# A decoder layer with two gated token mixers on eight cores: later query fetches, another bank for the bias transpose, spread masks, later merge transposes, and an early copy of the down weight

### What does this kernel compute?

```python
def token_mixer(u, ...):
    z = u @ w_in
    qa, ka, va, qn, kc, vc, ksl, vsl, kw, vw, g_nsa, g_merge = split(z)
    oa = banded_attention(rope(qa), rope(ka), va, 128, sinks)            # mixer A
    o_cmp, p_cmp = compressed_attention(qn, compress(kc), compress(vc))  # mixer B
    idx = select_blocks(p_cmp)                     # 16 blocks of 64 keys for each query
    o_slc = selected_attention(rope(qn), rope(ksl), vsl, idx)
    o_win = banded_attention(rope(qn), rope(kw), vw, 512, None)
    ob = gn[0] * o_cmp + gn[1] * o_slc + gn[2] * o_win
    y = sigmoid(gm[:, :, 0]) * (oa @ w_proj_a) + sigmoid(gm[:, :, 1]) * (ob @ w_proj_b)
    return y @ w_out

def reference(x, ...):
    h = layer_norm(ALPHA * x + token_mixer(x), ln1_g, ln1_b)
    f = (silu(h @ w_gate) * (h @ w_up)) @ w_down
    return layer_norm(ALPHA * h + f, ln2_g, ln2_b)
```

### What does the change do?

Five edits. (1) The fetch of a laid-out query block is queued in a list and issued at the next step, ahead of that step's stores. (2) The transpose of the selection bias goes to the upper end of bank 2 (compressed attention), no longer to bank 3, which the transposes of the outputs use. (3) In a row of mixer B the units that need a mask are spread between the others, so that selected and window units mix; the first and last unit of a branch are looked up in a table. (4) `c2_tr(t)` moves from the step of `c2_norm(t + 1)` to that of `c2_mm(t + 2)`. (5) In the merge of the first sequence the 22 blocks of the down weight are copied, with the cast, from device memory to device memory on GpSimd's queue; the first SwiGLU then loads them as bfloat16 on SyncE's queue.

```diff
+    def copy_wd(self, i):
+        if not i:
+            self.wb["wd"] = self.nc.dram_tensor("wd_b", list(self.dr["wd"].shape), BF16, kind="Internal").ap()
+            self.b_wb["wd"] = {}
+        b = self.b_wb["wd"][i] = Buf("wd")
+        self.s.dma("pool", (self.wb["wd"][:, i, :], self.dr["wd"][:, i, :]), writes=[b])
...
     def lay_out(self, place, src, bs, dst, b_dst):
         self.s.dma("sp", (self.qd[place], src), reads=[bs], writes=[self.b_qd[place]])
-        self.s.dma("sp", (dst, self.qd[place].rearrange("(j p) t -> p j t", j=4)), reads=[self.b_qd[place]],
-                   writes=[b_dst])
+        self.fetches.append(lambda: self.s.dma("sp", (dst, self.qd[place].rearrange("(j p) t -> p j t", j=4)),
+                                               reads=[self.b_qd[place]], writes=[b_dst]))
+
+    def fetch(self, keep=0):
+        while len(self.fetches) > keep:
+            self.fetches.pop(0)()
...
                 o, bo = self.rope_sum(t, bt)
+                self.fetch()
                 for h in range(2):
                     self.lay_out(8 * g + 2 * tc + h, o[h][:], bo[h], self.QaT[64 * g + 32 * h:64 * g + 32 * h + 32, :, ts_],
...
             self.cp(zq[h][:], self.banks[7][:], [self.b_bank[7]], [b_zq[h]], eng="act")
+            self.fetch()
             self.lay_out(16 + 8 * g + 2 * tc + h, zq[h][:], b_zq[h], self.Qn[64 * g + 32 * h:64 * g + 32 * h + 32, :, ts_],
...
-                if kt == 0:
+                if u == self.ends[(g, "s", qt)][0]:
                     self.force(("aug", g, qt))
...
                 def aug(qt=qt):
-                    tb = self.banks[B_TR][:].bitcast(BF16)
-                    self.tr(tb[0:96, 0:128], self.selb[:, 0:96], [self.b_selb], [self.b_bank[B_TR]])
+                    tb = self.banks[B_CMP][:].bitcast(BF16)
+                    self.tr(tb[0:96, 896:1024], self.selb[:, 0:96], [self.b_selb], [self.b_bank[B_CMP]])
...
-                        kt == k0 and h == 0, kt == qt and h == 3, [bpt, self.b_v[kt], self.b_one],
+                        u == first and h == 0, u == last and h == 3, [bpt, self.b_v[kt], self.b_one],
...
-                units += [(g, "s", qt, kt) for kt in range(qt + 1)]
-                units += [(g, "w", qt, kt) for kt in range(max(0, qt - 4), qt + 1)]
+                free = [(g, "s", qt, kt) for kt in range(qt)] + [(g, "w", qt, kt) for kt in range(max(0, qt - 3), qt)]
+                held = [(g, "s", qt, qt)] + ([(g, "w", qt, qt - 4)] if qt >= 4 else []) + [(g, "w", qt, qt)]
+                row, step = [], len(free) / len(held)
+                for i, u in enumerate(held):
+                    row += free[round(i * step):round((i + 1) * step)] + [u]
+                for kind in "sw":
+                    at = [i for i, u in enumerate(row) if u[1] == kind]
+                    self.ends[(g, kind, qt)] = (row[at[0]], row[at[-1]])
+                units += row
...
         for t in range(NT):
-            todo.append([(c2_mm, t)] + ([(c2_back, t - 1)] if t else []))
-            todo.append([(c2_norm, t)] + ([(c2_tr, t - 1)] if t else []))
-        todo += [[(c2_back, NT - 1)], [(c2_tr, NT - 1)]]
+            todo.append([(c2_mm, t)] + ([(c2_back, t - 1)] if t else []) + ([(c2_tr, t - 2)] if t > 1 else []))
+            todo.append([(c2_norm, t)])
+        todo += [[(c2_back, NT - 1), (c2_tr, NT - 2)], [(c2_tr, NT - 1)]]
...
             for fc in range(8):
+                i = 8 * tc + fc
+                if i < NHC and "wd" not in self.wb or i and len(self.b_wb["wd"]) == i < NHC:
+                    self.copy_wd(i)
                 c1(fc, tc)
```

More of the change, by code:

```diff
@@ L419, in body @@
         self.qd = self.nc.dram_tensor("qd", [48, 128, 512], BF16, kind="Internal").ap()
+        self.fetches = []
         self.b_qd = [Buf("qd%d" % i) for i in range(48)]
@@ L991, in aug @@
                 def aug(qt=qt):
-                    tb = self.banks[B_TR][:].bitcast(BF16)
-                    self.tr(tb[0:96, 0:128], self.selb[:, 0:96], [self.b_selb], [self.b_bank[B_TR]])
+                    tb = self.banks[B_CMP][:].bitcast(BF16)
+                    self.tr(tb[0:96, 896:1024], self.selb[:, 0:96], [self.b_selb], [self.b_bank[B_CMP]])
                     self.cp(Qr[64:96, :, qt * 128:(qt + 1) * 128],
-                            tb[64:96, 0:128].unsqueeze(1).to_broadcast([32, 4, 128]),
-                            [self.b_bank[B_TR], self.b_pad[g]], [b_aug[g][qt]])
+                            tb[64:96, 896:1024].unsqueeze(1).to_broadcast([32, 4, 128]),
+                            [self.b_bank[B_CMP], self.b_pad[g]], [b_aug[g][qt]])
                 self.defer(aug, 5, ("aug", g, qt))
@@ L1032, in pv_unit @@
             if kind == "s":
-                k0, vi, pv_i, tag = 0, 2 + g, B_SEL, "pvs"
+                vi, pv_i, tag = 2 + g, B_SEL, "pvs"
             else:
-                k0, vi, pv_i, tag = max(0, qt - 4), 4 + g, B_WIN, "pvw"
+                vi, pv_i, tag = 4 + g, B_WIN, "pvw"
+            first, last = self.ends[(g, kind, qt)]
             for h in range(4):
@@ L1038, in pv_unit @@
                         pt[:, j * 512 + h * 128:j * 512 + (h + 1) * 128], V[:, vi, kt, :],
-                        kt == k0 and h == 0, kt == qt and h == 3, [bpt, self.b_v[kt], self.b_one],
+                        u == first and h == 0, u == last and h == 3, [bpt, self.b_v[kt], self.b_one],
                         [self.b_bank[pv_i]], skip_group_check=True)
-            if kt == qt:
+            if u == last:
                 if kind == "s":
@@ L1045, in pv_unit @@
                     branch_done(g, qt, B_WIN, 8, 1)
+        self.ends = {}
         units = [(0, "c", 0, 0)]
@@ L1052, in mixer_b @@
                     units.append((nx // NT, "c", nx % NT, 0))
-                units += [(g, "s", qt, kt) for kt in range(qt + 1)]
-                units += [(g, "w", qt, kt) for kt in range(max(0, qt - 4), qt + 1)]
+                free = [(g, "s", qt, kt) for kt in range(qt)] + [(g, "w", qt, kt) for kt in range(max(0, qt - 3), qt)]
[6 more added lines that the diff above has]
+                    self.ends[(g, kind, qt)] = (row[at[0]], row[at[-1]])
+                if [u[1] for u in row].index("s") > 0 or row[-1][1] != "w":
+                    raise AssertionError
+                units += row
         for i in range(0, len(units), 2):
```

### Where does the old version spend its time?

How to read it: one execution, slowest core, us unless ns; L and a number is a source line. 1 busy time by engine, 2 the same in 40 slices (tenths; PEclk the granted TensorE clock), 3 DMA queues, 4 the chain that set the end, 5 groups by cost and what they waited for, 6 DMA issues and landing times.

```text
span 4828.6 us, 81987 instructions; the slowest of 8 cores (4763.4 to 4828.6 us)
## 1 busy us (share of the span) xinstructions
PE 4343.9 (90%) x26552; PEld 2127.8 (44%) x27000; DVE 2002.6 (41%) x4784; ACT 1746.8 (36%) x2187; POOL 989.6 (20%) x891
## 2 busy tenths in 40 slices
PE   6868899899987899999998789999998788999998
PEld 3434444344444444444444444444444444444443
DVE  2544454132465445422355444523136544542313
ACT  1368433111237843311125872321122685331111
POOL 4321122120342112101143111202024210210101
PEclk8999999999999999999999999999999999999887
DMA  8340236934232012335333002252432201124130
GB/s 146 125 105 2 56 103 151 230 95 127 82 98 66 2 62 79 121 124 140 83 100 126 2 24 74 71 171 79 148 95 84 90 2 54 70 96 153 66 92 35
DMA packets 225809, 438.16 MB, mean 91 GB/s; under 512 B 26864, under 2 KB 98928, under 8 KB 222192
## 3 DMA queue, kind: packets, MB, share of 16 engines
q1 hardware_dynamic: 189312, 380.01, 23.7%
q0 software_dynamic: 33008, 50.77, 7.2%
q10 hardware_dynamic: 3072, 2.10, 0.2%
HBM read 352.95 MB, written 124.31 MB: 99 GB/s over the span
## 4 chain that ended last, share of the span: by engine, by line
PE 70%; DMA 11%; ACT 8%; DVE 5%; issue 4%; SPq 1%; POOL 1%; DVEq 0%; POOLq 0%; ACTq 0%
PE bpair L317 24%; PE bpair L318 13%; PE bpair L315 8%; ACT pt L340 6%; DMA qd<-ro 5%; PE bpair L316 5%; PE bpair L307 4%; PE bpair L314 4%; PE bpair L302 3%; DMA qd<-zr 2%; PE bpair L308 2%; PE bpair L312 2%; DMA ffr<-wg 1%; PE bpair L335 1%; PE bpair L309 1%
## 5 line engine op out<-in xcount | busy, mean ns | idle before, releaser
L317 PE MATMUL bpair<-hT,ffr 128*128 128x512 bf16 x5512 | 1259.4, 389 | 28.1 <-DMA ffr<-wg 19.3
L340 ACT ACTIVATE pt<-bpair 128x1024 bf16<-128x1024 f32 (+1 forms) x1016 | 990.8, 1019 | 241.0 <-PE bpair L313 114.9
L317 PEld LDWEIGHTS bpair<-hT,ffr 128*128 128x128 bf16 x5632 | 558.4, 100 | 716.0 <-issue 148.8
L318 PE MATMUL bpair<-Wd,actf 128*128 128x512 bf16 x2756 | 635.4, 393 | 3.6
L344 DVE TENSOR_TENSOR actf<-sgt,bpair 128x512 bf16<-128x512 f32 x352 | 240.8, 688 | 950.6 <-PE bpair L317 928.5
L340 ACT ACTIVATE sgt<-bpair 128x512 f32<-128x512 f32 x352 | 207.9, 596 | 867.4 <-PE bpair L317 866.9
L302 PE MATMUL bpair<-xT,w 128*128 128x512 bf16 x1615 | 396.2, 398 | 101.2 <-DVE small L344 59.7
L315 PE MATMUL bpair<-xT,wgm 128*128 128x512 bf16 x1996 | 482.7, 382 | 3.5 <-issue 0.4
L318 PEld LDWEIGHTS bpair<-Wd,actf 128*128 128x128 bf16 x2816 | 282.8, 100 | 355.6 <-issue 100.4
L307 PE MATMUL bpair<-Qr,Ksl 128*128 128x512 bf16 x1088 | 341.6, 384 | 77.7 <-ACT pt L340 48.1
L344 POOL TENSOR_TENSOR sb_lnst<-sb_lnst,sb_mhalf 128x1 f32<-128x1 f32 x128 | 70.3, 549 | 1562.6 <-DVE sb_lnst L350 1562.6
(11 more groups left out here) (131 smaller groups left out, 4520.7 us busy)
## 6 DMA issues: line engine op xcount, KB each, us to landing
ffr<-wg_b SPq DMA_DIRECT2D x154, 256.0 KB, 3.1
ffr<-wu_b SPq DMA_DIRECT2D x154, 256.0 KB, 3.1
pre<-x SPq DMA_DIRECT2D x64, 512.0 KB, 3.5
hs<-pre SPq DMA_DIRECT2D x64, 512.0 KB, 2.6
H<-hs SPq DMA_DIRECT2D x64, 512.0 KB, 3.9
out<-H SPq DMA_DIRECT2D x64, 512.0 KB, 2.6
Wd<-wd_b SPq DMA_DIRECT2D x66, 256.0 KB, 4.4
xT<-xt POOLq DMA_DIRECT2D x16, 1024.0 KB, 15.2
```

The costliest lines, as they stand in the source:

```text
L317: "gu": lambda *a, **k: t.matmul(*a, **k),
L318: "dn": lambda *a, **k: t.matmul(*a, **k),
L340: return self.s.op("act", lambda: nc.scalar.activation(out=out, in_=in_, func=func, **kw), reads, writes, war)
```

### How long did it take before?

| | |
|---|---|
| median of 3 runs | 4913.55 us (4782.35 to 5346.75) |
| profiled execution, its time | 4829.63 us |
| its span, slowest core (others from 4763.4) | 4828.6 us |
| TensorE busy | 4343.9 us (90%) |
| VectorE, ScalarE, GpSimd busy | 2002.6, 1746.8, 989.6 us (41, 36, 20%) |
| chain that ended last | PE 70%, DMA 11%, ACT 8%, DVE 5%, issue 4% |
| of it: stores to the query scratch (`qd<-ro`, `qd<-zr`) | 5% and 2% |

### Did it help?

Run time went down by 2.4%.

The changed kernel takes 4670.67 us in the profiled execution, with a span of 4669.6 us on its slowest core (the others from 4655.8). The ratio of its time to that of the kernel before is 0.9761, 95% interval 0.9732 to 0.9789, so it is faster by 2.4%. The medians that stand with it, 4776.77 us over 4 runs (4670.67 to 4845.36) and 4848.8 us before, contain executions in which one half of the chip ran at a lower clock; the ratio and all that follows leave these out.

A forecast was written before the change was run, and what follows sets the result against it. TensorE was taken to fill most of the span, 4344 of 4829 us, the change acting on the other 485. Terms of 60, 10, 48, 30, 15 and 12 gave about 175 us off 4782 to 4829: 4640 us, 8 in 10 between 4550 and 4770.

The forecast's parts named there:

- Mixer A: Query layout through SyncE's queue: fetching one step later was to save 60 us of TensorE waits and 10 us by clock.
- The clock term: In mixer A's query layout: 10 us more from a better TensorE clock.
- Merge: Merge transposes wait 53.6 us for the cast; two steps behind it they find it done, saving 48 us.
- Mixer B: Selection bias transposes wait 62.7 us for the shared bank's copy: 30 us saved, and 15 us for masks no longer clustered.
- Down weight: First SwiGLU pass waits 19.3 us for its weights; less traffic there was to save 12 us.
- The danger that was named: 22 copies holding GpSimd's queue 20 us each delay SwiGLU's first pass some 200 us, ending near 4930; slower had 0.05.

### Why the total came out in the predicted range and the merge did not gain

**Main cause.** The kernel gained 2.4% because mixer A and mixer B lost 93.6 and 66.2 us over four sequences, and the merge gave 64.1 us of that back. The gain in mixer A is the late fetch: with that edit alone in the kernel before, the time fell to 0.9768 of it, as much as with all five edits (0.9761). Most of the gain in mixer B is the new bank of the bias transpose: with that edit alone undone the stage took 1078.5 us instead of 1033.4. The loss is the later step of the merge transposes: with that edit alone undone the kernel took 4596.88 us instead of 4670.67.

**The total.** Forecast were 4640 us, between 4550 and 4770, and a gain of some 175 us; measured were 4670.67 us and 99 us between equal cores (4765.6 to 4666.3). Direction and range held, but in part by luck. The merge came out 112 us worse than its forecast (a loss of 64.1 for a gain of 48); that the total still came within 31 us is owed to mixer A and mixer B, which gave 24 and 21 us more than forecast (93.6 for 70, 66.2 for 45), and to where the sum starts: 175 us off 4782 to 4829 is 4607 to 4654, and from the fastest execution before, at 4782.35, the forecast would have missed by 63.

**Mixer A: right, and undersized.** The prediction put the pace of mixer A down to SyncE's queue, which stood on the landing of each 2.05 us store before it issued the fetch, and counted 60 us of waits and 10 us of clock. The waits of SyncE for these stores, in the trace before and after (slowest core of each):

```profile
SPq L94 <- DMA qd<-ro: 239.4, 128, 9.2
```

```profile
SPq L94 <- DMA qd<-ro: 72.0, 65, 9.5
```

TensorE's idle time in the stage fell by 68.7 us (from 84.5 to 15.8) and its busy time by 24.9 (from 294.9 to 270.0), at a granted clock of 0.95 to 1.00 instead of 0.85 to 0.93. The clock term was the mis-sized one: 10 forecast, 25 measured. One attribution was also wrong without harm: the 27.8 us that the projections wait for the rotary products on VectorE were counted as partly due to SyncE's queue; 27.1 are still there, 13.0 of them in the projections of the first sequence. The chain in mixer A of the second sequence now runs mainly through TensorE itself, a third of it through the second query projection (33.1% from 1309 to 1400 us).

The Trainium skill, "DMA: Bandwidth & Descriptors", section "Anatomy of one DMA — SWDGE (gpsimd) path", has it that a wait on a semaphore is done by the issuing sequencer before the transfer starts, and that most of a transfer's fixed cost of about 2 us is the receipt of the write, for the queue of GpSimd. The trace agrees on the wait, and for SyncE's queue: 239.4 us of its time went into such waits, at 2.05 us from a store to its landing. How much of the 2.05 us is the receipt no run here shows.

**Merge: wrong in sign.** The step that failed reads: the transposes wait 53.6 us for the cast, two steps behind it they find it done, so 48 us are won. The first half is true (no wait for the cast is left) and the conclusion false; the merge lost 64.1 us instead. Two things were missed.

First, a wait of TensorE is worth its length only if nothing else ends at the same point. Behind the transposes stood the next product of the gates, which needs the PSUM bank that a sigmoid must empty, and this sigmoid stood behind the same cast in ScalarE's queue. When the transposes were put a step later and their copy ahead of the cast, the merge took 918.6 us against 915.1 before: TensorE waited 52.9 us for the sigmoid instead of 53.6 for the cast. That is a price of nothing where 48 us were counted.

Second, moving the transposes also moved their copy out of PSUM. It came to stand in ScalarE's queue between the cast and the sigmoid, 1.00 us each time, and each pair of steps (one block of 128 tokens) grew from 15.68 to 16.58 us. From the first output projection of the second sequence to the end of its merge TensorE's idle time rose by 9.4 us so; 5.0 us more came from its clock, which fell to 0.50 for 3.4 us after three of these longer waits. With the transposes put back, the merge took 917.5 us and no such fall was left. The Trainium skill, "TensorE: Matmul & The Clock Gate", in its table of specifications, calls the queues of ScalarE and VectorE strictly first in, first out. The trace agrees: before the change the cast waited 8.71 us for its input, and the sigmoids behind it started only as it ended, at 1849.38 us, though the first one's product had begun at 1843.07 and lasted 1.89 us.

The root was VectorE's order: the addition ahead of the cast had its input at 1838.71 us, but started at 1847.13, behind the next block's residual and statistics. With addition and cast moved half a step later, and the transposes left in their later step, the merge took 857.3 us, TensorE had no idle time in it (58.2 us before) and the kernel's ratio to that before was 0.9476. So the 53.6 us were there to be won, but at the cast and not at the transposes.

**Mixer B: right in size, with another split.** Forecast were 30 us for the bank and 15 for the spread masks. Undone one at a time, the bank was worth 45 us, 17.5 of them busy time at a better clock, and the spread 8; the wait did turn up in part at the scores, as forecast (15.4 to 36.9 us, core 0). Some 18 us of the stage's gain belong to the late fetch, which no term counted here: in the first sequence the round trips had run on into mixer B (290.2 to 270.5 us with that edit alone).

**Down weight: right, and undersized.** Forecast were 12 us; SwiGLU's first pass fell from 501.9 to 482.7 us, and TensorE's wait for gate weights from 19.3 to 4.2. This edit was not undone alone; but with the late fetch alone the first pass stayed at 502.5 us, so the fall does not come from there, and with the merge's steps put back it was 479.3. The other three passes each grew by 2.8 to 2.9 us through the tail of the merge's steps, and lost that again when these steps were put back. The danger that was named, copies that hold GpSimd's queue and delay the first weights, did not come: the merge of the first sequence, beside which the copies run, took 244.8 us where the others took 244.5 to 245.1. In the merge and the first pass the copies landed in 13.7 us in the median and the gate weights in 8.5, where they had taken 12.9 before. From the list of DMA issues (KB each, median us to landing), after:

```profile
wd_b<-wd POOLq DMA_DIRECT2D x22, 256.0 KB, 13.7
ffr<-wg POOLq DMA_DIRECT2D x22, 256.0 KB, 8.5
```

### To carry to other kernels

The length of a wait is not what its removal gives. It can be less, and here it was nothing in the merge: look at the instruction behind it, find what that one needs and when it would have come, and count only the difference. It can also be more: in mixer A, where TensorE's clock rose as well, 68.7 us less of idle time gave 93.6 us. When an instruction is moved, list what it pulls along on other engines (here a copy out of PSUM) and what stands behind that in their queues. An engine that idles 8.71 us in front of one instruction while work with ready inputs waits behind it is the place to change the order.

### What did the runs show of the hardware?

In two stages the granted clock went with TensorE's idle time, and in both directions. In mixer A the wait for the round trips had cost more than its length: with TensorE busy for 71.81 of 90.10 us the clock was 0.92, and with 68.82 of 73.60 it was 0.95 in the same sequence (the third and fourth reached 1.00, from 0.93 and 0.89), so that 24.9 of the 93.6 us won there are busy time. In the merge of the second sequence the waits of TensorE lasted 1.20 to 1.49 us before the change and 1.76 to 2.45 after it. After three of the longer ones, in 195.8 us, the clock fell to its lower level, 1.2 GHz; with the shorter ones it had stayed at 1.00. Over the four merges, from their first output projections on, that makes 10 to 12 falls on each of the eight cores, and none on any core before the change. With the copy ahead of the cast the waits were 1.25 to 1.75 us long, and the clock was 1.00 again over the same stretch, with no fall on any core. Neither term stood in the forecast at its size: 10 us for mixer A, nothing for the merge.
